# Hybrid decoder layer: order of loads and of engine work in the first three chunks

**Profile.** How to read it: one execution, slowest core, us unless ns; L and a number is a source line. 1 busy time by engine, 2 the same in 40 slices (tenths; PEclk the granted TensorE clock), 3 DMA queues, 4 the chain that set the end, 5 groups by cost and what they waited for, 6 DMA issues and landing times.

```text
span 716.9 us, 13825 instructions; the slowest of 8 cores (714.0 to 717.8 us)
## 1 busy us (share of the span) xinstructions
PE 631.2 (88%) x3930; PEld 315.2 (44%) x3930; DVE 449.6 (63%) x1271; ACT 365.9 (51%) x720; POOL 418.1 (58%) x377
## 2 busy tenths in 40 slices
PE   0189779899898999899989999899989999899984
PEld 0123335454454555354444544455435545355432
DVE  1044726867686666666676667666676668666635
ACT  1233245556454666556654655565555555554442
POOL 2156362476565666576756666566666666576640
PEclk9999999999999999999999999999999999999988
DMA  8999999112223222122232232322212221111113
GB/s 143 199 313 212 178 157 177 60 39 72 69 89 89 89 89 77 59 68 70 84 89 89 90 89 89 90 82 70 86 37 83 89 89 59 60 60 60 59 59 147
DMA packets 24465, 70.05 MB, mean 98 GB/s; under 512 B 2120, under 2 KB 7624, under 8 KB 24392
## 3 DMA queue, kind: packets, MB, share of 16 engines
q1 hardware_dynamic: 15848, 55.54, 24.4%
q0 software_dynamic: 8544, 13.63, 13.0%
HBM read 66.02 MB, written 16.78 MB: 115 GB/s over the span
## 4 chain that ended last, share of the span: by engine, by line
DVE 31%; PE 23%; issue 21%; POOL 10%; DMA 6%; ACT 5%; SPq 1%; DVEq 1%; ACTq 0%; POOLq 0%
PE pq L359 8%; PE pr L359 4%; DMA stage<-w_ada 4%; ACT onb L681 3%; PE p L359 3%; DVE Bt L873 3%; POOL X L258 3%; DVE gnst L818 3%; PE pq L420 3%; DMA xf<-x 3%; POOL lnr L239 3%; DVE gnb L843 3%; DVE At L869 2%; DVE y L858 2%; DVE lnst L818 2%
## 5 line engine op out<-in xcount | busy, mean ns | idle before, releaser
L359 PE MATMUL pr<-w_in_sb,hT 128*128 128x512 bf16 x760 | 174.4, 379 | 0.1
L359 PE MATMUL pq<-w_in_sb,hT 128*128 128x512 bf16 x512 | 129.4, 410 | 18.4 <-DVE tmpz L917 17.5
L359 PE MATMUL p<-w_in_sb,hT 128*128 128x512 bf16 x520 | 124.9, 384 | 0.0
L420 PE MATMUL pq<-w_out_sb,yT 128*128 128x512 bf16 x480 | 108.4, 379 | 2.9 <-DVE tmpz L917 1.1
L359 PEld LDWEIGHTS pr<-w_in_sb,hT 128*128 128x128 bf16 x760 | 71.8, 98 | 76.9 <-issue 2.2
L284 POOL TENSOR_TENSOR xb<-xb,tmpz 128x1024 f32<-128x1024 f32 x28 | 66.3, 2366 | 47.4 <-DVE tmpz L917 47.4
L359 PEld LDWEIGHTS pq<-w_in_sb,hT 128*128 128x128 bf16 x512 | 52.0, 104 | 92.2 <-issue 44.0
L672 ACT ACTIVATE vh<-pr,lnb,lnr 128x128 f32<-128x128 f32 x120 | 45.1, 457 | 83.5 <-DVE lnb L833 83.5
L681 ACT ACTIVATE onb<-p,gnb,gnr 128x128 bf16<-128x128 f32 x128 | 48.1, 456 | 75.1 <-DVE gnb L843 75.1
L245 POOL TENSOR_TENSOR vln<-vh,lngB 128x512 bf16<-128x512 f32 x32 | 40.6, 1270 | 64.3 <-ACT vh L672 62.0
L420 PEld LDWEIGHTS pq<-w_out_sb,yT 128*128 128x128 bf16 x480 | 45.5, 97 | 64.1 <-issue 12.4
(11 more groups left out here) (131 smaller groups left out, 1022.4 us busy)
## 6 DMA issues: line engine op xcount, KB each, us to landing
xf<-x SPq DMA_DIRECT2D x32, 512.0 KB, 4.7
xb<-x SPq DMA_DIRECT2D x32, 512.0 KB, 3.9
out<-xb SPq DMA_DIRECT2D x32, 512.0 KB, 3.7
w_in_sb<-w_in POOLq DMA_DIRECT2D x10, 512.0 KB, 32.1
stage<-w_ada POOLq DMA_DIRECT2D x8, 512.0 KB, 13.7
stage<-w_ada POOLq DMA_DIRECT2D x2, 1024.0 KB, 51.7
w_out_sb<-w_out POOLq DMA_DIRECT2D x2, 1024.0 KB, 63.4
xb<-w_in SPq DMA_DIRECT2D x3, 512.0 KB, 11.8
```

The source lines that it names most:

```text
L359: ins = e.matmul(ps, lhsT=hT[c % 3][:, k, :], rhs=w_in[:, k, col0:col0 + 512], start=(k == 0), stop=(k == 7))
L420: ins = e.matmul(b_z(c)[:, half * 512:(half + 1) * 512], lhsT=yT[c % 3][:, k * 128:(k + 1) * 128], rhs=w_out[:, k, half * 512:(half + 1) * ...
```

**Timings so far.**

| what | us |
|---|---|
| median of three runs | 721.09 (720.71 to 721.29) |
| the profiled execution's own time | 719.54 |
| span of its cores | 714.0 to 717.8 |
| TensorE busy, 0 to 62 us | 25.9 |
| TensorE busy, 62 to 134 us | 57.5 |
| TensorE busy, 134 to 700 us | 538.0 |

**Task.**

```python
mod = einsum('bd,de->be', silu(c), w_ada) + b_ada
shift, scale, gate = split(mod, 3, axis=-1)
h = rmsnorm(x, g_pre) * (1 + scale) + shift
gu, gv, gg, rq, rk, rv, rg = split(h @ w_in, 7 x 512 columns)
# gMLP, chunks of 128 positions, 4 groups
y_gmlp = gu * (tril(w_s) @ group_layernorm(gv) + b_s) * silu(gg)
# retention, 4 heads of 128, chunkwise with a decayed state
q, k = rotary(rq), rotary(rk) * 128 ** -0.5
o = ((q k^T) * decay) v + (q state) * q_decay;  state = state * chunk_decay + k^T v
y_ret = group_layernorm(o) * silu(rg)
out = x + gate * rmsnorm(concat(y_gmlp, y_ret) @ w_out, g_post)
```

**Modification.** x of chunks 1 and 2 is issued inside the row of query and key weights (before the fourth and the sixth of them), and that row now starts when seven blocks of `w_ada` are used, not six. The copy of `s4` comes before x of chunk 3; the retention norm's constants (own semaphore `c3`) and x of chunks 4 to 7 wait for weights of GpSimd's queue. The retention gates of chunks 1 and 2 go to the halves of `gp[0]`. On GpSimd, ScalarE and VectorE the work of the first chunks is put in another order.

```diff
@@ -76,7 +76,7 @@
         vp = [sb(f"vp{i}", [128, 512], BF16) for i in range(3)]
         vh = sb("vh", [128, 512])
         vln = [sb(f"vln{i}", [128, 512], BF16) for i in range(2)]
-        sgg0, ug, srg = sb("sgg", [128, 512]), sb("ug", [128, 512]), sb("srg", [128, 512])
+        sgg0, ug, srg0 = sb("sgg", [128, 512]), sb("ug", [128, 512]), sb("srg", [128, 512])
         X = [sb(f"X{i}", [128, 512]) for i in range(2)]
         onb = sb("onb", [128, 512], BF16)
         y = [sb(f"y{i}", [128, D], BF16) for i in range(2)]
@@ -128,6 +128,7 @@
 
         wq_stage = [t[:] for t in (At, Bt, xb[0], xb[1], xb[2], tmpz, gp[0], gp[1])]
 
+        srg = lambda c: (srg0[:], gp[0][:, 0:512], gp[0][:, 512:1024])[c] if c < N0 else srg0[:]
         sgg = lambda c: (sgg0[:], gp[1][:, 0:512], gp[1][:, 512:1024])[c] if c < N0 else sgg0[:]
 
         pq = es.enter_context(nc.psum_tensor("pq", [128, D], F32))
@@ -176,24 +177,24 @@
             load(identf[:], ident_d[:, :], "c0")
             front(0)
 
-            e.wait_ge(s_["pe_ada"], 3)
-            front(1)
-            e.wait_ge(s_["pe_ada"], 5)
-            front(2)
-            e.wait_ge(s_["pe_ada"], 6)
+            e.wait_ge(s_["pe_ada"], 7)
             for k in range(8):
+                if k in (3, 5):
+                    front(k // 2)
                 load(wq_stage[k], win_d[k * 128:(k + 1) * 128, O_RQ:O_RQ + 1024], f"wq{k}")
             load(cmask[:], cmask_d[:, :], "c1")
             load(wsTf[:], wsT_d[:, :], "c1")
             load(lngB[:], lng_d[:, :], "c2")
-            load(gngB[:], gng_d[:, :], "c2")
+            e.wait_ge(s_["dve_s4"], 2)
+            load(s4b[:], s4[1:2, :], "s4")
             front(3)
+            e.wait_ge(d_["w_gv"], 32)
+            load(gngB[:], gng_d[:, :], "c3")
+            e.wait_ge(d_["w_gu"], 32)
             front(4)
             front(5)
             front(6)
             front(7)
-            e.wait_ge(s_["dve_s4"], 2)
-            load(s4b[:], s4[1:2, :], "s4")
             for s in range(2, G + LO):
                 if s >= N0 and s + 5 < G:
                     front(s + 5)
@@ -255,7 +256,7 @@
 
             def x_(c):
                 e.wait_ge(s_["act_rg"], c + 1)
-                e.tensor_tensor(out=X[c % 2][:], in0=srg[:], in1=gngB[:], op=ALU.mult).then_inc(s_["pool_X"], 1)
+                e.tensor_tensor(out=X[c % 2][:], in0=srg(c), in1=gngB[:], op=ALU.mult).then_inc(s_["pool_X"], 1)
 
             def state(g):
                 e.wait_ge(s_["dve_T"], n_state(g))
@@ -299,28 +300,29 @@
                 e.dma_start(out=gate_stage[:, kk * 4096:(kk + 1) * 4096].rearrange("p (k c) -> p k c", k=4),
                             in_=wada_d[kk * 512:(kk + 1) * 512, 2048:3072].rearrange("(k p) c -> p k c", p=128)).then_inc(d_["gate"], 16)
             wload(w_out, wout_d, 0, D, "w_o")
+            e.wait_ge(d_["c2"], 16)
+            rot(0)
+            rot(1)
             rs(3)
-            rs(4)
-            e.wait_ge(d_["c2"], 32)
-            rot(0)
-            rs(5)
-            rot(1)
             state(0)
             lnr_(0)
+            gnr_(0)
             rot(2)
-            gnr_(0)
             ln(0)
             lnr_(1)
+            state(1)
             ln(1)
+            gnr_(1)
             lnr_(2)
-            state(1)
+            e.wait_ge(d_["c3"], 16)
             x_(0)
             yr(0)
             x_(1)
-            gnr_(1)
             yr(1)
             x_(2)
             ln(2)
+            rs(4)
+            rs(5)
             for s in range(N0, G + LO):
                 g, c = s - 1, s - LO
                 if s < G:
@@ -683,9 +685,9 @@
 
             def rg(c):
                 e.wait_ge(s_["pe_rg"], c + 1)
-                if c > 0:
+                if c >= N0:
                     e.wait_ge(s_["pool_X"], c)
-                e.activation(out=srg[:], in_=b_rg(c), func=AF.Silu).then_inc(s_["act_rg"], 1)
+                e.activation(out=srg(c), in_=b_rg(c), func=AF.Silu).then_inc(s_["act_rg"], 1)
 
             def gg(c):
                 e.wait_ge(s_["pe_gg"], c + 1)
@@ -719,25 +721,25 @@
             hT_half(1)
             hT_half(2)
             sq(3)
-            sq(4)
             xs(3)
-            xs(4)
-            sq(5)
             qkT_(0)
             s_bf(0)
+            vh_(0)
             qkT_(1)
-            vh_(0)
             on(0)
             vh_(1)
+            s_bf(1)
+            rg(0)
             vh_(2)
-            rg(0)
+            on(1)
             rg(1)
-            on(1)
-            s_bf(1)
             rg(2)
             gg(0)
             gg(1)
             gg(2)
+            sq(4)
+            xs(4)
+            sq(5)
             hT_half(3)
             yT_(0)
             for s in range(N0, G):
@@ -955,36 +957,36 @@
             e.tensor_tensor(out=qk0, in0=U[:, 0:512], in1=U[:, 512:1024], op=ALU.mult).then_inc(s_["dve_s4"], 1)
             e.wait_ge(s_["dve_s4"], 1)
             e.reduce_sum(out=s4[:], in_=h4(qk0), axis=mybir.AxisListType.X).then_inc(s_["dve_s4"], 1)
-            rt(3)
-            rt(4)
             rot_cos(0)
             rot_sin(0)
-            rt(5)
             rot_cos(1)
             rot_sin(1)
+            rt(3)
+            vp_(0)
+            vp_(1)
+            e.wait_ge(d_["c1"], 32)
+            e.tensor_tensor(out=h4(wsTb[:]), in0=h4(wsTf[:]), in1=cmask[:].unsqueeze(1).to_broadcast([128, 4, 128]), op=ALU.mult).then_inc(s_["dve_ws"], 1)
             rot_cos(2)
             rot_sin(2)
-            vp_(0)
-            vp_(1)
             vp_(2)
-            e.wait_ge(d_["c1"], 32)
-            e.tensor_tensor(out=h4(wsTb[:]), in0=h4(wsTf[:]), in1=cmask[:].unsqueeze(1).to_broadcast([128, 4, 128]), op=ALU.mult).then_inc(s_["dve_ws"], 1)
             mask(0)
             state(0)
             gv_stats(0)
             o_stats(0)
             lnb_(0)
+            gnb_(0)
             mask(1)
             state(1)
-            gnb_(0)
             gv_stats(1)
             lnb_(1)
+            o_stats(1)
             gv_stats(2)
+            gnb_(1)
             lnb_(2)
-            o_stats(1)
-            gnb_(1)
             ug_yg(0)
+            rt(4)
             ug_yg(1)
+            rt(5)
             hT_half(3)
             ug_yg(2)
```

More of the change, by code:

```diff
@@ L37 @@
 DMA_SEMS = (
-    "c0 c1 c2 wa0 wa1 wa2 wa3 wq0 wq1 wq2 wq3 wq4 wq5 wq6 wq7 w_gv w_rv w_rg w_gg w_gu w_o gate s4 "
+    "c0 c1 c2 c3 wa0 wa1 wa2 wa3 wq0 wq1 wq2 wq3 wq4 wq5 wq6 wq7 w_gv w_rv w_rg w_gg w_gu w_o gate s4 "
     "x0 x1 x2 xb0 xb1 xb2 o0 o1 o2"
```

**After the run.** Change in run time: +1.5%.

The changed kernel takes 730.91 us (median of 4 runs, 730.33 to 734.15) against 720.9 before: ratio 1.0149, interval 1.0117 to 1.018. It is 10 us slower. A mix is the product with the masked `w_s` of a chunk; y is the pair of outputs that the last projection takes.

A forecast was written before the change was run, and what follows sets the result against it. The prediction took the first 120 us to decide the time, as TensorE runs near 95% busy afterwards. Its sum was 721.1 + 8.6 (start) - 3 (middle) = 726.7 us, range 722.8 to 730.5 in 8 of 10 cases.

The forecast's parts named there:

- The start, 8.6 us: Before the first float32 product: x of chunk 2 lands about 46.5 us, so that product starts near 50.5, 8.6 us later.
- I count 3 us won: Middle, around the first mix: 4 us gained by separate gate buffers and earlier norm work, about 1 us lost to reordering.
- three pieces of reordered work: Middle: keys transposed later, value scaling earlier, squares of chunks 4 and 5 earlier; together they take about 1 us back.
- The third piece: Middle: squares of chunks 4 and 5 ahead of hT of chunk 3; part of about 1 us lost, not priced singly.
- The first piece: Middle: value scaling ahead of the third rotation; part of about 1 us lost, not priced singly.
- The second piece: Middle: keys transposed behind vh of chunk 0; part of about 1 us lost, not priced singly.
- what is lost in the first 120 us moves the end almost one for one: Before TensorE runs near 95% busy: time lost or won there shifts the kernel's end by almost the same amount.
- The strongest way to a faster kernel: Middle: TensorE waits of 1.1, 2.2, 0.6, 5.7 and 1.7 us half-clock products vanish, 718.4 us; faster by over 0.2%: chance 0.08.

**Why the prediction was right or wrong.**

The forecast was 726.7 us, with 722.8 to 730.5 as its range; the kernel took 730.91. The time rose, as forecast, but by 10.0 us and not by 5.6.

**The main cause.** The change loads x of chunk 2 behind five blocks of query and key weights, so it reaches ScalarE at 46.3 us instead of 36.3 (medians of the eight cores, as all times of stages here), and VectorE, whose program was left alone, takes that chunk's sum of squares before the shift and scale rows and `Lq` that the first float32 product needs. That product started at 49.9 us instead of 40.7. With the loads of x of chunks 1 and 2 alone put back, the rest of the change kept, the kernel took 721.21 us against 721.43 before (ratio 0.9972 to 1.0011); with these loads alone moved in the old kernel it took 732.54. That the way is through the order of the programs is shown by a third kernel: with x still late but the work on x of chunks 1 and 2 put behind what `Lq` needs on VectorE and GpSimd, and behind hT of the chunk before on ScalarE, the first product started at 36.4 us and the kernel took 724.22.

The Trainium skill, in "PSUM — Partial Sum Buffer", section "Engine vs sequencer instructions", says that the queues of ScalarE, VectorE and GpSimd are strictly first in, first out. The trace agrees: on the profiled core the instruction that makes the shift row, `shT`, had its input at 34.45 us and ran at 49.53, 0.2 us after the sum of squares ahead of it.

**The start, 8.6 us: right.** I had reckoned that x of chunk 2 lands three weight loads before the last one, at 46.5 us, and that the first product follows 4 us later, at 50.5, with no gap taken back behind it. ScalarE had it at 46.3 us (48.1 on the profiled core), the chain behind it took 3.6 us from the start of the squares to the product, and the product came at 49.9. That is 9.2 us late, and the first projection 9.1; the 8.6 were counted from 41.9 us, where the one core that I had read began, and the median was 40.7.

**"I count 3 us won" in the middle: this step failed.** I had the first mix, the product with the masked `w_s`, come 4 us forward by separate gate buffers and earlier norms, and three pieces of reordered work take about 1 us of that back. The gain was 5.3 us, but the three pieces cost 8.6: the kernel was 9.2 us late at the start, 8.6 at the first mix and 12.5 at the third transpose of y. As far as that point the sum should have had plus 3.3 where it had minus 3. In the time of the whole kernel the term is about nothing: with the two loads put back, all the rest of the change made 721.21 us of 721.43, as the 2.4 us that it had lost by the last transpose but one of y were down to 0.5 at the end. The third piece alone turned the gain into a loss: with it put right, 2.3 us were won between the first product and the third transpose of y, near the 3 of the forecast. By pieces, from the medians; only the third was tried by a run of its own, the first two are read from the traces:

- The first piece, the value scaling ahead of the third rotation, cost 1.4 us before the first transpose of queries and keys, which waits for the third rotation. VectorE's program now has chunk 3's sum of squares before the value scaling, and that chunk's x, issued at 73.5 us behind the copy of the first scores, reached ScalarE only at 83.05 on the profiled core:

```profile
83.05 1.06 ACT L636 ACTIVATE junk<-xf 128x1024 bf16<-128x1024 f32 x1 [18.75 <-DMA xf<-x]
...
84.30 0.15 DVE L806 TENSOR_SCALAR rtmp<-ssq 128x1 f32<-128x1 f32 x1 [3.47 <-ACT junk L636]
84.41 1.29 DVE L882 TENSOR_TENSOR vp<-p,cpk_sb 128x512 bf16<-128x512 f32 x2
...
85.61 0.68 DVE L968 TENSOR_TENSOR wsTb<-ug,cmask_sb 128x512 bf16<-128x512 f32 x1
86.21 1.22 DVE L871 TENSOR_TENSOR At<-pr,cosT 128x1024 f32<-128x1024 f32 x1
```

  The third rotation (the last row) had been able to start at 82.2 + 1.3 = 83.5 us, when GpSimd was through with the second, and started at 86.2. This core lost more than the others: TensorE waited 5.2 us there, and 3.9 by the median.
- The second piece: the scores of chunk 1 came another 3.4 us later, since ScalarE now makes vh of chunk 0 (the normalised `gv`) before it copies the transposed queries and keys of chunk 1. That copy, the last row, could have followed at 97.7 us, when ScalarE was through with the state:

```profile
97.11 0.63 ACT L711 ACTIVATE Sbf<-S 128x512 bf16<-128x512 f32 x1 [6.16 <-POOL S L265]
99.80 1.51 ACT L674 ACTIVATE vh<-pr,lnb,lnr 128x128 f32<-128x128 f32 x4 [2.06 <-DVE lnb L835]
101.19 1.04 ACT L660 ACTIVATE qkT<-pr 128x1024 bf16<-128x1024 bf16 x1
```

  TensorE waited 3.8 us there instead of 1.1, and behind that wait the two groups of eight 128x512 products took 3.62 and 2.76 us on this core, at a granted clock of 0.55 from 103 to 109 us, where the kernel before took 1.89 for each. By the median of the cores the two take 5.8 instead of 3.8 us.
- From there to the first mix 5.3 us were won, those 2.0 us already paid. As forecast, the waits of 5.7 us for the third gate and of 2.2 us for the first retention norm are gone; the gate buffers and the earlier norms were not tried apart. Less the 1.4 and 3.4 us, that leaves about 0.6 us at the mix.
- The third piece: between the mix and the third transpose of y 3.8 us were lost (27.9 us instead of 24.1). ScalarE now scales chunk 4 and squares chunk 5 before it makes hT of chunk 3 (the normalised, transposed x); the sum of chunk 4 waits in VectorE's program behind the first gating, and its power in GpSimd's behind the third vln (that `gv` times its weight). The timeline after shows the 2.84 us that this cost ScalarE:

```profile
124.21 0.55 POOL L235 TENSOR_TENSOR rstd<-rtmp,neghalf 128x1 f32<-128x1 f32 x1
124.91 1.15 ACT L642 ACTIVATE xsb<-xf,rstd 128x1024 bf16<-128x1024 f32 x1 [2.84 <-POOL rstd L235]
...
127.00 1.49 ACT L652 ACTIVATE hT<-p,shT,gsT 128x128 bf16<-128x128 bf16 x4
```

  With hT of chunk 3 put ahead of that scaling and those squares, the stretch took 22.4 us, so the piece cost 5.5; the stretch before held slow products behind the wait for the third gate, and those are gone (from the first mix to the first transpose of y 6.1 us before, 4.3 after). That kernel took 729.05 us, 1.0089 of the kernel before.

I had seen all three pieces in the diff, but priced them far too low: each waits for an input that the work behind it does not need. I also left out of the sum the half clock that followed two of these waits.

**That what is lost in the first 120 us moves the end almost one for one: right for the loop.** The kernel was 12.5 us late at the third transpose of y and 12.8 at the last but one. Then 2.0 us came back before the end of the span; about half of that is clock, told below. By the medians that makes 9.2 at the start, 3.3 in the middle and 0.3 in the loop, less 2.0: 10.8 us.

**The strongest way to a faster kernel**, 718.4 us, asked that every one of four waits of TensorE in the middle go, with no new one. The two largest went, 5.7 and 2.2 us; the one of 0.6 us stayed at 0.7 (up to 1.7 on other cores), the one of 1.1 us grew to 3.8, and two that I had not counted on grew too, from 2.6 to 5.2 (3.9 by the median) and from 0.6 to 4.1 us.

**What to carry to other kernels.**

Before a load is moved later, look in every engine's program for the first instruction that needs it, and then at what stands behind that instruction: here a 0.15 us instruction that waited for a late load held the first float32 product by 9 us. Whoever changes the order of the loads has to change the order of all programs that take them, and a forecast has to price each piece of work put ahead of another by the input that it waits for, not by its own length. A wait saved at one point counts only once it is carried to where the steady loop begins.

**What the runs showed of the hardware that I had not expected.**

After the 4.1 us wait TensorE's granted clock was 0.53 of full speed from 130 to 136 us, close to the lower of its two levels (1.2 of 2.4 GHz), and the eight 128x512 products there took 3.62 us; with hT of chunk 3 put ahead of the work on chunks 4 and 5, after a wait of 0.75 us, it was 1.00 from 124 to 130 us, and they took 1.89. Near the end it differs by core and by kernel. Behind a wait of some 3 us, the 16 output products of the fourth chunk from the end took 3.6 to 6.1 us in the kernel before (4.1 or more on six of eight cores), and 3.4 to 3.6 on all cores of the changed kernel; core 5 of the kernel before (granted clock 0.76 from 690 to 700 us):

```profile
689.99 6.01 PE L420 MATMUL pr<-w_out_sb,yT 128*128 128x512 bf16 x16
```

and core 5 of the changed one (1.00 from 700 to 710 us):

```profile
700.10 3.62 PE L422 MATMUL pr<-w_out_sb,yT 128*128 128x512 bf16 x16
```

By the means over cores, 4.8 against 3.6 us, that is about 1.2 of the 2.0 us that came back at the end. The late loads do not make this difference: with them alone moved in the old order, these products took 5.6 to 6.2 us on six of eight cores, and with them put back in the new order 3.4 to 3.6 on all; with hT of chunk 3 put first they took 6.0 to 6.1 on two of eight. The wait alone does not either, as it was 3.15 to 3.24 us on every core of the kernels before and after. Why the clock fell in the one and not in the other was not tried.

x of chunk 3, nearly alone on SyncE's queue, took 9.5 us from issue until ScalarE had it, beside GpSimd's weight loads, while the median over all loads of x in the kernel before is 4.7 us from issue to landing. Of those loads issued in its first 140 us, beside weights as here, it is 10.3 us. The Trainium skill, "DMA: Bandwidth & Descriptors", section "Queues, rings and completion order", says that each DMA engine takes turns between the queues that have work for it; the slower landing of x beside the weights fits that, but no run here isolates it.
